# Feed-forward stages: the gated values of most steps are turned by VectorE in 32x32 blocks instead of by TensorE

## What was changed

`pe_turns` lists the tiles and steps that TensorE still turns: the first step of tile 0 (of tile 1 too in the first stage) and the last step of both tiles. For all others `dve_turn_blocks` does the transposition on VectorE: an instruction takes 32 partitions (32 tokens) of `hidden`, one 32-wide block of each 128-wide half of the tiles in question, turns each 32x32 block, and writes it to the 32 partitions that the features of that block belong to, in the second half of `hidden` (`h_t`). `block_turns` pairs (0, i+1) with (1, i), which end in the same unit, and spreads the 16 instructions of a pair over four units, four in each (over two units where a tile stands alone). `act_h` and `dve_h` then read `h_t` in SBUF instead of the PSUM bank for these.

```diff
--- before.py
+++ after.py
@@ -111,7 +111,7 @@
         S = {n: ctx.enter_context(nc.semaphore(n)) for n in PER}
         for n in ("hi_ready", "lo_ready", "used", "x_in0", "x_in1", "x_rest", "first_half", "const_in", "rest_in", "ones_set", "tables_in",
                   "tables_turned", "tables_out", "lb_step", "x_out", "held", "rows_in",
-                  "gu_done0", "silu0", "silu1", "gated0", "gated1", "h_turned0", "h_turned1",
+                  "gu_done0", "silu0", "silu1", "gated0", "gated1", "h_turned", "h_blocks",
                   "h_hi0", "h_hi1", "h_lo0", "h_lo1", "acc_done0",
                   "ln_resid", "ln_mean", "ln_xg", "ln_ss", "ln_var", "ln_rstd", "x_ready",
                   "post_ss", "post_scaled", "post_sum", "post_var", "post_rstd",
@@ -185,6 +185,8 @@
 
         hidden_flat = hidden[:, :]
         h32 = hidden[:, 0:512].rearrange("p (t f) -> p t f", t=NT)
+        h32_blocks = hidden[:, 0:512].rearrange("p (t j b c) -> p (t j) b c", t=NT, j=2, b=4)
+        h_t = hidden[:, 512:1024].rearrange("p (t j n) -> p (t j) n", t=NT, j=2)
         ht_hi, ht_lo = (m[:, :, :].rearrange("p k t -> p (k t)")[:, 0:1024]
                         .rearrange("p (t s j n) -> p t s j n", t=NT, s=2, j=2) for m in (mt_hi, mt_lo))
 
@@ -424,14 +426,48 @@
             if t == 1:
                 mm.then_inc(S["used"], 1)
 
+        def pe_turns(s):
+
+            return ([(1, 0)] if s == 0 else []) + [(0, 0), (0, STEPS - 1), (1, STEPS - 1)]
+
+        def turned_count(s, t, i):
+            before = ffn_no(s) * 3 + (1 if s else 0)
+            order = [(0, 0)] + [e for e in pe_turns(s) if e != (0, 0)]
+            return before + order.index((t, i)) + 1
+
         def pe_turn_hidden(pe, s, t, v):
 
             for n in range(STEPS):
-                if v == turn_after(n):
+                if v == turn_after(n) and (t, n) in pe_turns(s):
                     pe.wait_ge(S[f"gated{t}"], h_count(s, n))
                     for a in range(2):
                         mm = pe.transpose(gu_bank(t, n)[:, a * P:(a + 1) * P], h32[:, t, a * P:(a + 1) * P], ident)
-                    mm.then_inc(S[f"h_turned{t}"], 1)
+                    mm.then_inc(S["h_turned"], 1)
+
+        def block_turns(s):
+
+            begin = {}
+            for v in range(UNITS["ffn"]):
+                for i in range(STEPS):
+                    for t, u in ((0, v), (1, behind(s, v))):
+                        if u == gu_end(i) and (t, i) not in pe_turns(s):
+                            begin.setdefault(9 if s and t + i == 1 else v + 1, []).append((t, i))
+            return [(v, 2 * len(tiles), sorted(tiles)) for v, tiles in sorted(begin.items())]
+
+        def blocks_count(s, n):
+
+            return sum(len(block_turns(r)) for r in range(s) if STAGES[r] == "ffn") + n + 1
+
+        def dve_turn_blocks(dve, s, tiles, a):
+
+            c = slice(2 * tiles[0][0], 2 * tiles[-1][0] + 2)
+            p = slice(32 * a, 32 * a + 32)
+            for t, i in tiles:
+                dve.wait_ge(S[f"gated{t}"], h_count(s, i))
+            for b in range(4):
+                ins = dve.transpose(h_t[32 * b:32 * b + 32, c, p], h32_blocks[p, c, b, :])
+            if a == 3:
+                ins.then_inc(S["h_blocks"], 1)
 
         def pe_turn_half(pe, s, t, h):
 
@@ -496,15 +532,23 @@
             else:
                 dve.tensor_tensor(h32[:, t, :], h32[:, t, :], up, ALU.mult).then_inc(S[f"gated{t}"], 1)
 
-        def act_h(act, s, t, i):
-            act.wait_ge(S[f"h_turned{t}"], h_count(s, i))
-            act.activation(ht_hi[:, t, i % 2], gu_bank(t, i)[:, 0:FB].rearrange("p (j n) -> p j n", j=2), ACT.Copy)\
-               .then_inc(S[f"h_hi{t}"], 1)
+        def turned_h(s, t, i):
+
+            if (t, i) in pe_turns(s):
+                return gu_bank(t, i)[:, 0:FB].rearrange("p (j n) -> p j n", j=2)
+            return h_t[:, 2 * t:2 * t + 2, :]
+
+        def act_h(act, s, t, i, blocks=None):
+            if blocks is None:
+                act.wait_ge(S["h_turned"], turned_count(s, t, i))
+            else:
+                act.wait_ge(S["h_blocks"], blocks_count(s, blocks))
+            act.activation(ht_hi[:, t, i % 2], turned_h(s, t, i), ACT.Copy).then_inc(S[f"h_hi{t}"], 1)
 
         def dve_h(dve, s, t, i):
             dve.wait_ge(S[f"h_hi{t}"], h_count(s, i))
-            dve.tensor_tensor(ht_lo[:, t, i % 2], gu_bank(t, i)[:, 0:FB].rearrange("p (j n) -> p j n", j=2),
-                              f32(ht_hi[:, t, i % 2]), ALU.subtract).then_inc(S[f"h_lo{t}"], 1)
+            dve.tensor_tensor(ht_lo[:, t, i % 2], turned_h(s, t, i), f32(ht_hi[:, t, i % 2]), ALU.subtract)\
+               .then_inc(S[f"h_lo{t}"], 1)
 
         def act_ffn(act, s):
             b, n = FIRST[s], UNITS["ffn"]
@@ -530,14 +574,18 @@
                 hi_upto(act, b + v + RING - LAG)
                 if s == 0 and v == TOGETHER + 3:
                     act_lower_bounds(act)
+                for g, (v0, length, tiles) in enumerate(block_turns(s)):
+                    if v == v0 + length:
+                        for t, i in tiles:
+                            act_h(act, s, t, i, g)
                 for i in range(STEPS):
                     if (i or s == 0) and v == gu_end(i):
                         act_silu(act, s, 0, i)
                     if behind(s, v) == gu_end(i):
                         act_silu(act, s, 1, i)
-                    if v == turn_after(i) + 1:
+                    if v == turn_after(i) + 1 and (0, i) in pe_turns(s):
                         act_h(act, s, 0, i)
-                    if behind(s, v) == turn_after(i) + 1:
+                    if behind(s, v) == turn_after(i) + 1 and (1, i) in pe_turns(s):
                         act_h(act, s, 1, i)
             act_norm_sq(act, s, 0)
             act_silu(act, s, 1, STEPS - 1)
@@ -585,15 +633,23 @@
                     dve_tables(dve)
                 if s == 0 and v == TOGETHER + 4:
                     dve_lower_bounds(dve)
+                for v0, length, tiles in block_turns(s):
+                    if v == v0 + length:
+                        for t, i in tiles:
+                            dve_h(dve, s, t, i)
                 for i in range(STEPS):
                     if (i or s == 0) and v == gu_end(i):
                         dve_gate(dve, s, 0, i)
                     if behind(s, v) == gu_end(i):
                         dve_gate(dve, s, 1, i)
-                    if v == turn_after(i) + 1:
+                    if v == turn_after(i) + 1 and (0, i) in pe_turns(s):
                         dve_h(dve, s, 0, i)
-                    if behind(s, v) == turn_after(i) + 1:
+                    if behind(s, v) == turn_after(i) + 1 and (1, i) in pe_turns(s):
                         dve_h(dve, s, 1, i)
+                for v0, length, tiles in block_turns(s):
+                    if v0 <= v < v0 + length:
+                        for a in range(4 * (v - v0) // length, 4 * (v - v0 + 1) // length):
+                            dve_turn_blocks(dve, s, tiles, a)
             dve_norm_start(dve, s, 0)
             dve_norm_var(dve, s, 0)
             dve_gate(dve, s, 1, STEPS - 1)
```

## What the kernel has to compute

```python
D_FF = 2816                       

def swiglu(x, w13, w2):           # w13: 1024 x 5632, w2: 2816 x 1024
    a, b = jnp.split(x @ w13, 2, axis=-1)
    return (jax.nn.silu(a) * b) @ w2

# block 1: x = layer_norm(ALPHA * x + 0.5 * swiglu(x, ...), ...)
# block 2: x = x + 0.5 * rms_norm(swiglu_2(rms_norm(x, g0), ...), g1)
```

## Where the time went without the edit

| | |
|---|---|
| median of 3 runs | 2156.84 us (2156.11 to 2157.31) |
| profiled execution, its own time | 2156.89 us |
| span of the profile | 2154.8 us |
| TensorE busy, multiplications | 2140.1 us, 99% |
| TensorE weight loads (beside them) | 1805.6 us, 84% |
| VectorE busy | 1314.2 us, 61% |
| ScalarE busy | 1070.8 us, 50% |
| granted TensorE clock | 0.999 of full speed |
| DMA, mean over the span | 183 GB/s |
| chain that ended last, by engine | PE 96%, DVE 2%, issue 1% |

### Its profile

One profiled execution on the slowest core, in us unless ns is written; L12 is line 12 of the kernel. 1 busy time (PEld: TensorE's weight loads), 2 busy tenths in 40 slices (PEclk: granted clock), 3 DMA queues, 4 the chain that ended last, 5 costly groups with the idle time before them and its releaser, 6 DMA issues.

```text
span 2154.8 us, 27856 instructions
## 1 busy us (share of the span) xinstructions
PE 2140.1 (99%) x10882; PEld 1805.6 (84%) x10882; DVE 1314.2 (61%) x1828; ACT 1070.8 (50%) x1540; POOL 65.5 (3%) x107
## 2 busy tenths in 40 slices
PE   8999999999999999999999999999999999999998
PEld 7888999888888899988888888878888888878887
DVE  5556766555655677665565556785556556577554
ACT  5444554444544455454454446564445445665443
POOL 0000010000000001000000000010000000001000
PEclk9999999999999999999999999999999999999999
DMA  7766754666666584566656666337666665644663
GB/s 240 239 188 182 210 181 140 215 186 189 201 186 189 172 231 141 196 196 189 188 179 208 187 184 183 116 118 224 186 189 201 188 186 168 179 133 147 188 187 98
DMA packets 313942, 393.65 MB, mean 183 GB/s; under 512 B 17828, under 2 KB 272052, under 8 KB 313812
## 3 DMA queue, kind: packets, MB, share of 16 engines
q1 hardware_dynamic: 309120, 375.52, 57.8%
q0 software_dynamic: 4528, 16.29, 2.4%
q10 hardware_dynamic: 164, 0.06, 0.0%
HBM read 390.75 MB, written 1.05 MB: 182 GB/s over the span
## 4 chain that ended last, share of the span: by engine, by line
PE 96%; DVE 2%; issue 1%; DMA 0%; ACT 0%; SPq 0%; POOL 0%; DVEq 0%; POOLq 0%
PE bank L307 26%; PE bank L309 26%; PE bank L308 26%; PE bank L301 4%; PE bank L302 4%; PE bank L303 4%; PE bank L433 2%; PE bank L446 1%; PE bank L1382 1%; DVE w_lo L291 1%; PE bank L1403 1%; PE bank L916 1%; DVE hidden L1804 0%; PE bank L1392 0%; PE bank L1477 0%
## 5 line engine op out<-in xcount | busy, mean ns | idle before, releaser
L291 DVE TENSOR_TENSOR w_lo<-stage,w_hi 128x1024 fp32r<-128x1024 f32 x711 | 865.2, 1224 | 644.9 <-ACT w_hi L284 643.9
L284 ACT ACTIVATE w_hi<-stage 128x1024 fp32r<-128x1024 f32 x711 | 746.3, 1058 | 711.1 <-PE bank L309 575.1
L307 PE MATMUL bank<-w_hi,xt_hi 128*128 128x512 f32 x1760 | 699.4, 397 | 0.4 <-DVE xt_lo L760 0.2
L309 PE MATMUL bank<-w_hi,xt_lo 128*128 128x512 f32 x1760 | 687.1, 390 | 0.0
L308 PE MATMUL bank<-w_lo,xt_hi 128*128 128x512 f32 x1760 | 686.0, 390 | 0.0
L309 PEld LDWEIGHTS bank<-w_hi,xt_lo 128*128 128x128 f32 x1760 | 330.6, 188 | 70.8
L307 PEld LDWEIGHTS bank<-w_hi,xt_hi 128*128 128x128 f32 x1760 | 330.9, 188 | 68.5 <-issue 3.1
L308 PEld LDWEIGHTS bank<-w_lo,xt_hi 128*128 128x128 f32 x1760 | 331.2, 188 | 64.4
L307 PE MATMUL bank<-w_hi,mt_hi 128*128 128x512 f32 x768 | 303.3, 395 | 0.0
L309 PE MATMUL bank<-w_hi,mt_lo 128*128 128x512 f32 x768 | 299.8, 390 | 0.0
L308 PE MATMUL bank<-w_lo,mt_hi 128*128 128x512 f32 x768 | 299.0, 389 | 0.0
(11 more groups left out here) (263 smaller groups left out, 1411.0 us busy)
## 6 DMA issues: line engine op xcount, KB each, us to landing
stage<-in_ffn_w SPq DMA_DIRECT2D x352, 256.0 KB, 3.3
stage<-in_ffn_w_in SPq DMA_DIRECT2D x352, 256.0 KB, 3.3
stage<-in_ffn_w SPq DMA_DIRECT2D x88, 512.0 KB, 3.6
stage<-in_ffn_w_out SPq DMA_DIRECT2D x88, 512.0 KB, 3.7
stage<-in_w_in SPq DMA_DIRECT2D x80, 512.0 KB, 4.5
stage<-in_mix_w_in SPq DMA_DIRECT2D x56, 512.0 KB, 4.0
stage<-in_w_out SPq DMA_DIRECT2D x16, 512.0 KB, 4.3
stage<-in_mix_w_out SPq DMA_DIRECT2D x16, 512.0 KB, 3.3
```

Source lines behind the costliest of these rows:

```text
L284: act.activation(w_hi[:, u % RING, :], stage[:, u % STAGED, :], ACT.Copy).then_inc(S["hi_ready"], 1)
L291: dve.tensor_tensor(w_lo[:, u % RING, :], stage[:, u % STAGED, :], f32(w_hi[:, u % RING, :]), ALU.subtract).then_inc(S["lo_ready"], 1)
L307: pe.matmul(o, m_hi, hi, start=first, stop=False)
L309: return pe.matmul(o, m_lo, hi, start=False, stop=last)
```

## Timing with the edit

New time over old: 0.9977, so close to no change.

With the change the kernel takes 2153.21 us (median of 20 runs, 2145.26 to 2156.40) against 2157.26 us before (20 runs, 2156.11 to 2157.95). The ratio is 0.9977, 95% interval 0.9971 to 0.9983: faster by 4 us, not by the 35.5 us that were forecast. The runs of the changed kernel also lie eleven microseconds apart, those of the kernel before two.

A forecast was written before the change was run, and what follows sets the result against it. TensorE was taken to set the time: 302 transposes are 37 us, counted as 35.5 because stage ends may hide a little, so 2156.8 - 35.5 = 2121.3 us. Range 2117 to 2138 us; faster by over 0.2% at 0.89.

The forecast's parts named there:

- The saving on TensorE: Feed-forward stages: 302 of 352 transposes leave TensorE at 0.12 us each, 37 us, of which 35.5 us was counted on.
- The added work on VectorE: Feed-forward stages, six steps: 16 block transposes add 4.6 us to VectorE's 9.0; 13.6 us still fits into 16.3.
- The rival in which a block transpose costs twice as much: At 0.57 us each VectorE needs 18.1 us for six steps, becomes slowest, about 2250 us; slower in general had 0.07.
- the turned values are wanted two steps after they are ready: Feed-forward stages: TensorE needs the turned values only two steps after they are ready; no time was given for it.
- Small delays should be absorbed: Within a step four block transposes take 1.1 us; gaps before low parts average 0.9 us, with units of weights ready.

## Looking back

### Why the forecast of 2121 us was wrong

**The saving on TensorE was right.** The forecast took 0.12 us for each of the 302 transposes that leave TensorE, 37 us, and counted on 35.5, as the ends of stages might hide a little. In the middle of a stage the period of 72 multiplications fell from 16.81 to 16.32 us, and with 254 transposes off TensorE, and TensorE still turning the first pair and the last tile but one, the kernel took 2127.92 us against 2158.00, 0.118 us for each. At that price 302 of them are 35.8 us. That this meets the 35.5 is luck: the traces show nothing hidden at the ends of stages, but a transpose cost 4% less than forecast.

**The added work on VectorE was about right.** The forecast took 286 ns for a block transpose of 32 x 128 from an operation of 128 elements, 4.6 us for a pair of tiles. It took 303 ns, 1.25 us for four in a row, 5.0 us for a pair, and VectorE is busy 13.65 of 16.32 us. The forecast of 13.6 held, in part because two small errors offset each other: the block transposes are busy for 4.85 us and not 4.6, the rest of a period for 8.8 and not 9.0. The rival in which a block transpose costs twice as much did not come. The block transposes of the changed kernel, for two tiles at once and for one:

```profile
L468 DVE STREAM_TRANSPOSE hidden<-hidden 32x128 f32<-32x128 f32 x1136 | 343.7, 303 | 19.0
L468 DVE STREAM_TRANSPOSE hidden<-hidden 32x64 f32<-32x64 f32 x144 | 34.0, 236 | 2.0
```

The two sizes are 67 ns apart for 64 elements, 1.05 ns for an element. The plain subtraction of VectorE has the same price by the profile of the kernel before: 1224 ns for 1024 elements and 417 for 256 are 1.05 ns for an element too. The Trainium skill, "Vector Engine (DVE) Microarchitecture Reference", section "3.8 The reshape front-end and per-opcode configuration", calls the transpose "Pipelined to sustain one element per cycle per lane". The rows agree so far as they show the same time for a further element in the transpose as in the subtraction.

**The step that failed: "the turned values are wanted two steps after they are ready".** A step of that sentence is one unit of weights, 2.72 us of TensorE. It holds in the middle of a stage and was taken for all of it. There the high and low parts of the turned values are made five units after the gate and used two units later. At the start of each stage but the first, the first pair, tile 0 of step 1 and tile 1 of step 0, is begun only at unit 9, when tile 1 is through, is spread over four units, and its parts come at unit 13, one unit before the down product wants them. Those units are also the ones in which VectorE is late: its gate for tile 1 of step 0 stands behind low parts whose weights landed late after the turn of the stage (they did before the change too, at no cost). In the longest case, at the start of the seventh stage, 16 transposes (5.0 us) and four low parts of weights between them (1.25 us each) fill ten microseconds from that gate, while TensorE wants the values 7.5 us after it. In the first stage the order does leave two units, but there TensorE works on tile 0 alone in units 10 to 15, so a unit takes it half as long, 1.4 us: from the later gate of the pair, done at 33.9 us, VectorE needs until 46.7 us for the first low part, and TensorE waits from 44.4. At the end of a stage eight small block transposes of tile 1 of step 9, 2 us, stand before the low part of the last step of tile 0, which TensorE wants next. TensorE waited fifteen times, 20.0 us in all, eight times at starts (13.7 us) and seven times at ends (6.2 us).

**That is the main cause, shown by changing only the order.** With all block transposes kept and only the first pair of each stage put into two units instead of four, the kernel took 2134.69 us: 18.5 us of the missing gain came back. With the last group, tile 1 of step 9, begun one unit later as well it took 2131.52 us, another 3.2 us less. Of the 32 us that separate 2153.2 from 2121 these two moves give 21.7.

**How a wait costs more than itself.** A wait of 20.0 us in all doesn't make up the gap. Each restart loses about 0.25 us beyond the idle time: one wait shown as 1.42 us put 1.82 us between two starts that are normally 0.227 us apart, and the next start was late again; fifteen restarts are some 3.7 us. And the granted clock fell to half, from 2.4 to 1.2 GHz, twice: for 3.4 us, from 1.1 us after a wait of 2.52 us had ended, and for 6.8 us, from inside the wait of 3.20 us. In these stretches the multiplications start 0.43 us apart instead of 0.227, and the two cost about 4.2 us together. In the profiled execution (2148.35 us) the sum is, roughly, 35.8 - 20.0 - 3.7 - 4.2 = 7.9 us, and the span fell by 8.2. The median execution is 4.9 us slower than that one, and no trace shows its waits. The clock is part of it: the 20 executions took 2145 to 2156 us at mean granted clocks of 0.998 down to 0.995, and 0.003 of the mean clock is an estimated 6.5 us of 2150, as a stretch at half the clock lowers the mean and delays the work by the same half of its length. The rest of the spread is not explained; two executions at the same 0.997 took 2148.35 and 2155.31 us. The kernel with the short first pair, whose longest wait for turned values was 1.1 us in its trace, stayed at 0.999 to 1.000 and within 1.3 us, in four executions. The Trainium skill, "TensorE: Matmul & The Clock Gate", section "Part 1: The HAM clock gate", calls the slow level the default that activity releases. The fall inside the longest wait agrees with it; the other fall came only when TensorE was multiplying again, and after a wait of 2.77 us in the same execution none came.

**"Small delays should be absorbed" failed too, by about 5 us.** The forecast weighed VectorE's load only in the middle of a stage. With all turns left on TensorE and the same block transposes added for nobody's use, the kernel took 2163.06 us against 2158.00. None of it is lost in the middle; it is lost near the start of the first stage, where VectorE makes tables (2.5 us), and at four stage ends, where the normalization is queued (0.8 us each). So the placement of the transposes explains most of what was missing, and the load itself a small part. The kernel in which TensorE turns the first pair and the last tile but one loses nothing at these places, and it is 3.6 us faster than the one in which only the order is mended, though it has 48 more transposes on TensorE.

**What stays open.** The kernel in which only the order of both groups is mended (2131.52 us) is 9.3 us above what 302 x 0.118 us would give (2158.0 - 35.8 = 2122.2). Its trace shows where: 3.4 us near the start of the first stage and about 1.0 us at each of four stage ends, the places where the load alone cost 2.5 and 0.8 us; 1.3 us at each of two waits of TensorE for VectorE in the mixers; and 0.5 and 1.2 us at the starts of the fifth and seventh feed-forward stages, where two units for the first pair are still too late. These come to some 2 us more than the 9.3; in the profiled execution x landed 1.0 us earlier than before the change, and the rest of the difference is not assigned. Why the waits in the mixers appear when the feed-forward stages before them are faster was not tried; one of them is also there in the kernel with the edges on TensorE.

### What to carry to other kernels

Work that is moved to an engine with room must be checked for when its result is ready, stage start and stage end by themselves: count the units between the last piece and its use in each place and the time that the consumer takes for them there, and add what stands in the same queue. Spreading the pieces evenly over a period was harmless here where the result had two units of slack and costly where it had one; there put them together and first, or leave them where they were. And a wait of TensorE costs more than its idle time: the restart, and where it is long, possibly the clock.

### What the runs showed that was not expected

- The granted clock fell to half shortly after a wait of TensorE of 2.52 us and inside one of 3.20 us, but not with one of 2.77 us, in one and the same execution. Twenty executions of this kernel differed by up to 11 us; four of the kernel whose longest such wait was 1.1 us differed by 1.3 us.
- At the start of a stage weights landed late in the kernel before too (high parts waited 2.94 and 2.52 us for them at the start of the seventh feed-forward stage), and nothing in its time showed it. The change used up the slack that had hidden them.
- A block transpose of 32 partitions costs hardly more than an ordinary operation of as many elements (303 against 286 ns for 128), so 16 of them for two tiles of 128 x 256 are paid by the elements in a row, though each uses only a quarter of the partitions.
- VectorE can be busy 84% of a period (13.65 of 16.32 us), feeding TensorE's weights at the same time, without TensorE losing anything, as long as what it delivers is ordered early enough.
